# Layer norm moments by token on the partitions, sums behind the last slab, and an odd ramp that takes high halves first

**Trace summary.** How to read it: one execution, slowest core, us unless ns; L and a number is a source line. 1 busy time by engine, 2 the same in 40 slices (tenths; PEclk the granted TensorE clock), 3 DMA queues, 4 the chain that set the end, 5 groups by cost and what they waited for, 6 DMA issues and landing times.

```text
span 2627.1 us, 40216 instructions
## 1 busy us (share of the span) xinstructions
PE 2556.9 (97%) x14762; PEld 2499.2 (95%) x14762; DVE 1754.6 (67%) x2778; ACT 955.3 (36%) x1251; POOL 885.3 (34%) x584
## 2 busy tenths in 40 slices
PE   5899999999999999999999989999999999999997
PEld 1599999999999999999999989999999999999996
DVE  1357666667666666667643379999999999574213
ACT  1233333333333333334322254433333333463223
POOL 0010000001000000000344466666666666572444
PEclk7999999999999999999999999999999999999998
DMA  9775555556555555554444434334344444463332
GB/s 377 296 221 178 188 177 175 185 193 198 186 174 183 172 188 176 187 180 166 145 139 143 141 107 131 130 132 134 130 133 135 135 134 132 168 217 128 123 127 81
DMA packets 129645, 436.10 MB, mean 166 GB/s; under 512 B 16240, under 2 KB 26736, under 8 KB 129536
## 3 DMA queue, kind: packets, MB, share of 16 engines
q1 hardware_dynamic: 114336, 406.09, 45.6%
q0 software_dynamic: 5408, 12.81, 1.9%
q10 hardware_dynamic: 9792, 15.73, 1.7%
HBM read 423.03 MB, written 15.18 MB: 167 GB/s over the span
## 4 chain that ended last, share of the span: by engine, by line
PE 93%; DVE 3%; DMA 2%; ACT 1%; SPq 1%; issue 1%; POOL 0%; ACTq 0%; DVEq 0%; POOLq 0%
PE bank L467 30%; PE bank L469 29%; PE bank L468 29%; DMA map<-in_w_ada_dram 2%; PE bank L579 1%; PE bank L483 1%; DVE o_lo L1069 1%; DVE w_lo L369 1%; PE bank L561 1%; PE bank L522 0%; ACT w_hi L656 0%; PE bank L570 0%; SPq L411 0%; PE bank L562 0%; PE bank L494 0%
## 5 line engine op out<-in xcount | busy, mean ns | idle before, releaser
L467 PE MATMUL bank<-h_hi,w_hi 128*128 128x384 f32 x3584 | 1211.2, 338 | 10.1 <-DVE h_lo L908 9.1
L469 PE MATMUL bank<-h_hi,w_lo 128*128 128x384 f32 x3584 | 1200.1, 335 | 0.0
L468 PE MATMUL bank<-h_lo,w_hi 128*128 128x384 f32 x3584 | 1199.7, 335 | 0.0
L656 ACT ACTIVATE w_hi<-raw 128x1024 fp32r<-128x1024 f32 x576 | 597.2, 1057 | 806.7 <-PE bank L469 740.3
L369 POOL TENSOR_TENSOR w_lo<-raw,w_hi 128x1024 fp32r<-128x1024 f32 x247 | 603.2, 2458 | 563.2 <-ACT w_hi L656 560.9
L467 PEld LDWEIGHTS bank<-h_hi,w_hi 128*128 128x128 f32 x3584 | 674.6, 188 | 25.9 <-issue 19.8
L468 PEld LDWEIGHTS bank<-h_lo,w_hi 128*128 128x128 f32 x3584 | 674.8, 188 | 0.7
L469 PEld LDWEIGHTS bank<-h_hi,w_lo 128*128 128x128 f32 x3584 | 674.4, 188 | 0.0
L369 DVE TENSOR_TENSOR w_lo<-raw,w_hi 128x1024 fp32r<-128x1024 f32 x329 | 409.6, 1258 | 377.5 <-ACT w_hi L656 362.5
L1270 DVE SCALAR_TENSOR_TENSOR bank<-up,cw,bank 128x399 f32<-128x399 f32 x896 | 487.0, 626 | 0.0
L467 PE MATMUL bank<-o_hi,w_hi 128*128 128x384 f32 x1024 | 344.0, 336 | 3.8 <-DVE o_lo L1069 3.8
(11 more groups left out here) (151 smaller groups left out, 1373.2 us busy)
## 6 DMA issues: line engine op xcount, KB each, us to landing
raw<-in_w_in_even_dram SPq DMA_DIRECT2D x256, 512.0 KB, 4.1
raw<-in_w_in_odd_dram SPq DMA_DIRECT2D x192, 512.0 KB, 3.3
raw<-in_w_ada_dram SPq DMA_DIRECT2D x120, 512.0 KB, 4.1
map<-in_w_ada_dram SPq DMA_DIRECT2D x64, 512.0 KB, 15.4
raw<-in_w_out_even_dram SPq DMA_DIRECT2D x64, 512.0 KB, 3.4
raw<-in_w_out_odd_dram SPq DMA_DIRECT2D x64, 512.0 KB, 3.3
gates<-sg ACTq DMA_DIRECT2D x32, 192.0 KB, 2.3
lg<-gates ACTq DMA_DIRECT2D x32, 192.0 KB, 3.7
```

The source lines that it names most:

```text
L467: pe.matmul(out, w_hi[slot][:, t, :], hi[:, kk, :], start=(kk == 0), stop=False)
L468: pe.matmul(out, w_hi[slot][:, t, :], lo[:, kk, :], start=False, stop=False)
L469: mm = pe.matmul(out, w_lo[slot][:, t, :], hi[:, kk, :], start=False, stop=last)
L656: act.activation(w_hi[mine][:], raw[slot][:], ACT.Copy).then_inc(hi_ready, 1)
```

**Timings so far.**

| what | value |
|---|---|
| median of 3 runs | 2635.76 us (2633.23 to 2636.85) |
| the profiled execution | 2629.1 us, span 2627.1 us |
| TensorE busy | 2556.9 us, 97% |
| VectorE busy | 1754.6 us, 67% |
| ScalarE busy | 955.3 us, 36% |
| GpSimd busy | 885.3 us, 34% |
| mean granted TensorE clock | 0.986 of full speed |
| DMA | 436.10 MB, mean 166 GB/s |

**Reference program.**

```python
def layernorm(x, g, b):
    xf = x.astype(jnp.float32)
    mu = jnp.mean(xf, axis=-1, keepdims=True)
    var = jnp.mean(jnp.square(xf - mu), axis=-1, keepdims=True)
    y = (xf - mu) * lax.rsqrt(var + LN_EPS)
    return (y * g + b).astype(x.dtype)

for l in range(DEPTH):                       # DEPTH = 2: even layer, odd layer
    h_p = y_p * (1.0 + sc_c) + sh_c          # context tokens; h_s alike for the latent ones
    ...                                      # even: attention and short convolution; odd: conformer
    y_p = layernorm(ALPHA * y_p + gt_c * o_p, ln_g[l], ln_b[l])
    y_s = layernorm(ALPHA * y_s + gt_s * o_s, ln_g[l], ln_b[l])
```

**Change tried.** Both layer norms of `x` (`token_moments`, calls 0 and 2) are worked out with the tokens on the partitions. A tile is taken as the weights of three matmuls with one column of ones, which leaves three columns of 128 token sums in the spare part of the bank. Mean, variance, reciprocal and root are taken on 128x3 columns, and TensorE spreads mean and reciprocal root back over the partitions with three transposes each of a broadcast column. All these sums stand behind the last slab; GpSimd adds one tile more to them (`POOLED`). GpSimd gets its mean by a copy from the bank. The table of the root is loaded earlier, in the last pair of the projection, and in layer 0 ScalarE's split of slabs 2 and 3 now stands behind the root. The low half of each input tile comes one step earlier in VectorE's order. In the odd ramp the first three tiles are taken with both `h_hi` products of three slabs first, and the `h_lo` products behind them. In the output norm VectorE does the affine step of tiles 6, 11 and 15. The norm inside the odd layer (call 1) keeps its form.

```diff
--- before.py
+++ after.py
@@ -177,13 +177,15 @@
 for _t in range(KD):
     _body, _pair = (1, 3 + _t) if _t < 4 else (_t // 4 + 1, 1 + _t % 4) if _t < KD - 4 else (3, 6 + (_t > KD - 4))
     ADDED.setdefault((_body, _pair), []).append(_t)
-POOLED = KD - 2
+POOLED = KD - 1
 CALLS = (POOLED, KE - 2, POOLED)
 BEFORE = (0, KD, KD + KE)
 CLEARED = (1, 2 + POOLED, 3 + POOLED + KE - 2)
 CENTERED_BY_DVE = (0, 2, 4, 6, 8, 10)
 CENTERED_BY_POOL = tuple(t for t in range(KD) if t not in CENTERED_BY_DVE)
-LAST_ORDER = (0, 1, 2, 3, 4, 5, 6, 7, 8, 9, 10, 11, 12, 13, 14, 15)
+CENTERED_EARLY = (0, 2)
+AFFINE_BY_DVE = (6, 11, 15)
+AFFINE_BY_ACT = tuple(t for t in range(KD) if t not in AFFINE_BY_DVE)
 
 
 class Steps:
@@ -256,6 +258,7 @@
         total = placed("total", [T], F32, at)
         rstd = placed("rstd", [T], F32, at + T * 4)
         square = [placed(f"square{e}", [T], F32, at + (2 + e) * T * 4) for e in range(2)]
+        mean_col, square_col, var_col, rstd_col = (rstd[:, 4 * n:4 * n + 3] for n in range(4))
 
         part = placed("part", [2, CHUNK], F32, at)
 
@@ -343,6 +346,7 @@
         head_done = sem("head_done")
         skewed, bias_landed, cache_landed, bias_ready = (
             sem(n) for n in ("skewed", "bias_landed", "cache_landed", "bias_ready"))
+        affine_done = sem("affine_done")
         kv_stored, kt_free, y_stored = sem("kv_stored"), sem("kt_free"), sem("y_stored")
         osplit_top, osplit_ready = sem("osplit_top"), sem("osplit_ready")
         z_added, z_ready, x_scaled, total_ready = (sem(n) for n in ("z_added", "z_ready", "x_scaled", "total_ready"))
@@ -353,6 +357,8 @@
             sem(n) for n in ("u_ready", "pivot_ready", "pivot_applied", "energy_ready"))
         mean_taken, mean_known, context_ready = sem("mean_taken"), sem("mean_known"), sem("context_ready")
         inv_var_ready, rstd_ready = sem("inv_var_ready"), sem("rstd_ready")
+        sums_ready, mean_col_ready, mean_spread, rstd_spread = (
+            sem(n) for n in ("sums_ready", "mean_col_ready", "mean_spread", "rstd_spread"))
         un_ready, us_ready, mixed_ready = (sem(n) for n in ("un_ready", "us_ready", "mixed_ready"))
 
         def evicted(eng, ph, i, s):
@@ -435,8 +441,11 @@
                 for r, (_, s, _) in enumerate(OUT1.order):
                     load(OUT1, i, r, slab_of(OUT1, r, w_out_odd, i * 4 + s))
 
-            for n, t in enumerate(LAST_ORDER):
-                sp.wait_ge(x_ready, KD + n + 1)
+            for t in range(KD):
+                if t in AFFINE_BY_DVE:
+                    sp.wait_ge(affine_done, AFFINE_BY_DVE.index(t) + 1)
+                else:
+                    sp.wait_ge(x_ready, KD + AFFINE_BY_ACT.index(t) + 1)
                 sp.dma_start(yT[:, t, :], x[:, t, :]).then_inc(y_stored, 16)
             sp.wait_ge(y_stored, 16 * KD)
             sp.wait_ge(kv_stored, 32 * HEADS)
@@ -589,18 +598,41 @@
 
             def out_projection(ph, layer):
                 for i in range(ph.bodies):
-                    for k in range(ph.nw if i < ph.bodies - 1 else ph.nw - 1):
+                    for k in range(ph.nw):
                         slab(ph, i, k, o_hi, o_lo, (osplit_ready, KE * layer) if i == 0 and k % 4 == 0 else None)
                         if i == 1 and k == 2:
                             pe.wait_ge(z_added, 4 * layer + 1)
                             pivot_sum(x[:, 0, :])
                         if not layer and i == ph.bodies - 1 and k == 11:
                             turn_late()
-                slab(ph, ph.bodies - 1, ph.nw - 1, o_hi, o_lo, None, 0, SLAB_K // 2)
-                gathered(2 * layer)
-                last_blocks(2 * layer, x, (KD - 2,), KD, z_ready, KD * layer)
-                slab(ph, ph.bodies - 1, ph.nw - 1, o_hi, o_lo, None, SLAB_K // 2, SLAB_K)
-                last_blocks(2 * layer, x, (KD - 1,), KD, z_ready, KD * layer)
+                token_moments(2 * layer, x, KD * layer)
+
+            def token_columns(b, src, first, last):
+                for n in range(T // P):
+                    mm = pe.matmul(bank[b][:, T + n:T + n + 1], src[:, n * P:(n + 1) * P], ones[:, 0:1],
+                                   start=(first and n == 0), stop=(last and n == T // P - 1))
+                return mm
+
+            def spread(b, column):
+                for n in range(T // P):
+                    ins = pe.transpose(bank[b][:, n * P:(n + 1) * P], column[:, n:n + 1].to_broadcast([P, P]), eye)
+                return ins
+
+            def token_moments(call, src, count):
+
+                pe.wait_ge(total_ready, CLEARED[call] + CALLS[call])
+                token_columns(B_S1, total, True, False)
+                pe.wait_ge(energy_ready, CLEARED[call] + CALLS[call])
+                token_columns(B_S0, energy, True, False)
+                pe.wait_ge(z_ready, count + KD)
+                token_columns(B_S1, src[:, KD - 1, :], False, True).then_inc(sums_ready, 1)
+                pe.wait_ge(squared, BEFORE[call] + KD)
+                pe.wait_ge(square_used, BEFORE[call] + KD - 1)
+                token_columns(B_S0, square[(KD - 1) % 2], False, True).then_inc(square_used, 1)
+                pe.wait_ge(mean_col_ready, call // 2 + 1)
+                spread(B_S1, mean_col).then_inc(mean_spread, 1)
+                pe.wait_ge(rstd_ready, call + 1)
+                spread(B_S0, rstd_col).then_inc(rstd_spread, 1)
 
             def gathered(call):
 
@@ -625,7 +657,22 @@
             def ahead(k, t):
                 slab(ODD, 0, k, h_hi, h_lo, (h_ready, KD) if k in (0, 3) else None, t, t + 1)
 
-            for k, t in RAMP:
+            HIGH_FIRST = 3
+            for t in range(HIGH_FIRST):
+                pe.wait_ge(top_ready, KD + t + 1)
+                for k in range(3):
+                    if not t:
+                        odd, ready = ODD.low(0, k)
+                        pe.wait_ge(bank_free[ODD.bank(0, k)[0]], ODD.bank(0, k)[1])
+                        pe.wait_ge(lo_ready[odd], ready)
+                    slot, out = ODD.w(0, k) % RING, STRIP[ODD.bank(0, k)[0]][:, 0:T]
+                    pe.matmul(out, w_hi[slot][:, t, :], h_hi[:, t, :], start=(t == 0), stop=False)
+                    pe.matmul(out, w_lo[slot][:, t, :], h_hi[:, t, :], start=False, stop=False)
+                pe.wait_ge(h_ready, KD + t + 1)
+                for k in range(3):
+                    slot, out = ODD.w(0, k) % RING, STRIP[ODD.bank(0, k)[0]][:, 0:T]
+                    pe.matmul(out, w_hi[slot][:, t, :], h_lo[:, t, :], start=False, stop=False)
+            for k, t in RAMP[3 * HIGH_FIRST:]:
                 ahead(k, t)
             for k in range(6, ODD.nw):
                 slab(ODD, 0, k, h_hi, h_lo)
@@ -758,6 +805,8 @@
                                 advance(n)
                         for t in ADDED.get((i, pair), ()):
                             square_of(2 * layer, t, x, z_ready, KD * layer)
+                            if t == KD - 2:
+                                act.activation(rstd[:, T - 1:T], ones[:, 0:1], ACT.Sqrt)
 
                 for n in () if layer else STEPS_OF[-1]:
                     advance(n)
@@ -771,18 +820,17 @@
                     act.wait_ge(square_used, BEFORE[call] + t - 1)
                 act.activation(square[t % 2][:], src[:, t, :], ACT.Square).then_inc(squared, 1)
 
-            def root(call, to):
+            def root(call, to, inverse):
                 act.wait_ge(inv_var_ready, call + 1)
-                act.activation(to, rstd[:], ACT.Sqrt).then_inc(rstd_ready, 1)
+                act.activation(to, inverse, ACT.Sqrt).then_inc(rstd_ready, 1)
 
             def affine(layer, t):
                 g, b = (par_of(n)[:, layer * KD + t:layer * KD + t + 1] for n in ("ln_g", "ln_b"))
                 act.activation(x[:, t, :], x[:, t, :], ACT.Identity, bias=b, scale=g).then_inc(x_ready, 1)
 
             out_projection(OUT0, 0)
+            root(0, rstd_col, var_col)
             split_high(ODD, 0, 1)
-            act.activation(cond[:, 0, 0:1], ones[:, 0:1], ACT.Sqrt)
-            root(0, bank[B_S0][:, 0:T])
             for t in range(KD):
                 act.wait_ge(context_ready, t + 1)
                 act.activation(made[t % 3][:, TC:T], x[:, t, TC:T], ACT.Identity,
@@ -859,13 +907,12 @@
                 if n == NORM_FROM - 1:
                     for k in range(4):
                         gate_in(k)
-                    root(1, rstd_bank)
+                    root(1, rstd_bank, rstd[:])
                 odd_step(n)
 
             out_projection(OUT1, 1)
-            act.activation(cond[:, 0, 0:1], ones[:, 0:1], ACT.Sqrt)
-            root(2, bank[B_S0][:, 0:T])
-            for t in LAST_ORDER:
+            root(2, rstd_col, var_col)
+            for t in AFFINE_BY_ACT:
                 act.wait_ge(scaled, KD + t + 1)
                 affine(1, t)
 
@@ -1184,7 +1231,7 @@
 
             def moments(call, width, mean=None):
 
-                dve.wait_ge(mean_done, call + 1)
+                dve.wait_ge(mean_done, 1)
```

(53 more changed lines are left out.)

**Effect.** Run time stayed within half a per cent, down by 0.49%.

| | before | changed |
|---|---|---|
| median | 2636.31 us (2633.23 to 2637.86, 4 runs) | 2622.91 us (2619.35 to 2623.75, 4 runs) |
| ratio | | 0.9951, 95% interval 0.9939 to 0.9962 |
| span of the profiled execution | 2627.1 us | 2622.2 us |
| TensorE busy | 2556.9 us | 2559.2 us |

The kernel is 13.4 us faster, 10 to 16 us by the interval. The two profiled spans differ by only 4.9 us. The reason lies far ahead of the change: the first pivot sum of layer 0, a matmul by ones at a fixed place of TensorE's program, starts at 1326.5 us in the trace of before and at 1331.7 us in that of the changed kernel. The profiled execution of before, 2629.1 us, was shorter than every one of its timed runs. Another 0.4 us lies outside the span: the time of a run exceeds its span by 2.0 us in the kernel before and by 1.6 in the changed one.

A forecast was written before the change was run, and what follows sets the result against it. TensorE was taken as busy 97% of the span, so only its pauses at the two norms could be won. Tail 5 us plus odd layer 7 us made 12 us, 2635.8 to 2624 us, range 2619 to 2629.

The forecast's parts named there:

- The sum: Whole kernel: tail 5 us plus pause ahead of the odd layer 7 us, 12 us in all, 2635.8 to 2624.
- The slab: Last slab of the projection: with the gathered sums behind it instead of inside, 2.3 us are given back.
- The narrow moments: Tail norm: moments and reciprocal on three columns, about 0.2 us each; first scaled tile at 2608.4 instead of 2613.2, 4.8 earlier.
- the same cut: Ahead of the odd layer: the tail's cut brings VectorE's first scale from 1525.20 to near 1519.9.
- The affines: Output norm in the tail: three affines given to VectorE make it the pace, about 10.8 us, 0.3 won at most.
- so the lead lasts: Odd ramp: TensorE starts 6.6 us earlier and stays ahead, a tile costing it 1.56 us against VectorE's 1.37.
- The stall called hidden: Start of odd layer: GpSimd's slab split waits for ScalarE, 0.6 us of stall at tile 2, claimed hidden.
- The clock: Start of the odd ramp: TensorE's half clock of its first 5 us was said to stay.
- The way to the other side: Both norms: splits, narrow operations' latencies, low clock in the thin stretch and VectorE's affines give 2637 us; slower 0.02.

**Why the prediction was right in the sum and wrong in one stretch.**

**What made the kernel faster.** The traces are read in two stretches, each counted from VectorE's residual add of tile 14: to the pivot sum of the odd layer (75.1 us before, 69.7 after), and in the last layer to the end (27.6 before, 22.8 after). Two things at each norm made them shorter. First, the sums no longer stand in the middle of the last slab. With only that changed (two of the four pairs of wide matmuls moved behind the slab, the other two dropped because GpSimd adds tile 14), the kernel was 4.5 us faster (ratio 0.9983, interval 0.9973 to 0.9993), and the stretches were 2.6 and 2.4 us shorter. Second, mean, variance and reciprocal are taken on 128x3 columns. The changed kernel is another 2.8 and 2.4 us shorter, and with the old ramp, splits and affines put back 3.5 and 2.8. The single largest piece is VectorE's reciprocal, which fell from 2.55 to 0.18 us; the three wide operations ahead of it took 0.56 us each and take 0.16. With everything else of the change put back, except the order of VectorE's low halves, the kernel took 2622.91 us, the same as with all of it. That order was not tried by itself; it can bear on the first stretch only.

The Trainium skill, in "VectorE: DVE Perf Modes" (section "First, the fixed hardware budget"), says that the reciprocal is an iterative divide with a repeat count of 8. The trace agrees that it is dear by the element: 2.55 us for a 128x384 tile, where a plain operation on the same shape took 0.56.

**The sum.** 2624 us was forecast and 2622.91 measured, from 5 us in the tail and 7 us ahead of the odd layer. The stretches show 4.8 and 5.4 us, 10.2 together. The timed gain of 13.4 us has an interval of 10 to 16. Another 0.4 us lies between the time of a run and its span (2.0 us before, 1.6 after). Whether the 2.8 us that are left are real was not settled. The part ahead of the first pivot sum differed by up to 7.7 us between single executions of these kernels (1326.5 to 1334.2 us), and there is only one trace of the kernel before. Measured by the stretches the forecast of 12 us was 1.8 too high, nearly all of it ahead of the odd layer. The middle of the range was therefore hit in part by luck.

**The slab, right and 0.3 too small.** The forecast was 2.3 us given back by each uninterrupted slab. The add of the last tile came 2.6 us earlier in both layers. The 2.3 us had been counted to the start of the slab's next matmul (2603.71); the one behind it followed 0.47 us later and not 0.17, which was lost too:

```profile
2604.18 0.34 PE L468 MATMUL bank<-o_lo,w_hi 128*128 128x384 f32 x1
```

**The narrow moments, right in size, but the terms don't add up to it.** The first scale of the tail was forecast 4.8 us earlier. Counted from the add of tile 14 it came 5.1 us earlier (8.51 against 13.63). Slab 2.3, plus moments and reciprocal on columns 3.4, less two spreads of 0.9 and a copy of 0.56, is only 3.4 us; 4.8 comes out if one spread alone is subtracted. In the trace neither spread set the pace. The mean's ran beside the variance, the root's (0.90 us, at half clock; the mean's took 0.52) beside the copy and the two centrings, which VectorE did without a pause from the reciprocal to the first scale: the copy was on the path and cost 0.48 us. That the forecast was nearly right although its terms give less is luck in part. Ahead of the odd layer "the same cut" was taken as 5.3 us and not as 4.8; there the first scale came 5.9 us earlier (8.06 against 13.92), as only one tile is centred ahead of it.

**The affines, right that they win next to nothing.** At most 0.3 us was forecast for giving three affines to VectorE. From the first scale to the last affine it went from 11.18 to 11.07 us, 0.1 won, and from there to the end from 2.75 to 3.23 us, 0.5 lost: the last two tiles now end 0.1 us apart on two engines, and their stores leave together. With all 16 affines on ScalarE the tail was 22.5 instead of 22.8 us, and the way from the last affine to the end 2.8 us again. That the store loses by this closeness is a reading of the times and was not tried by itself.

**The step that failed: "so the lead lasts".** The forecast gave TensorE a ramp 6.6 us earlier and kept all of it, because 9 matmuls per tile cost 1.56 us and VectorE brings a tile each 1.37. The start was right, 7.0 us. The lead did not last. VectorE's chain has more in it than the tiles: it also splits slab 4 (1.22 us) ahead of the low half of tile 12, and it stood 0.87 us at tile 2. The low half of tile 12, the last that TensorE waits for, came 5.4 us earlier, and 5.4 us is what the stretch gained. TensorE caught up with it at tiles 11 and 12 and waited 2.44 us instead of 0.85; the trace of before had shown that it catches up there. With the old ramp alone put back TensorE started 0.8 us later, the wait at tile 11 was gone, and the stretch kept its 69.7 us. The rate at which tiles come was compared without asking where TensorE meets the chain again.

**The stall called hidden was not hidden.** GpSimd's centring waits for its split of slab 2, which waits for ScalarE's split, which now stands behind the root. This was forecast as 0.6 us at tile 2, off the path. It was 0.87 us and on the path, because the chain it delays is the one that TensorE waits for. With ScalarE's two splits back ahead of the root the wait was gone and the stretch fell by 0.9 us, from 69.66 to 68.75.

**The clock, right where it was named.** The half clock at the start of the ramp stayed: the granted clock was 0.50 for the first 4.8 us of the ramp before and for the first 4.6 after. The way to the other side had feared a low clock in the longer thin stretch. It came for the root's spread in the tail (0.90 us, where it took 0.54 at full clock in layer 0), hidden behind VectorE's copy and centrings.

**What to carry to other kernels.**

Where a reduction over partitions ends in a chain of small steps on a token vector, put the tokens on the partitions before the reciprocal: here 384 columns became 3, and with the spreads included each norm got some 2.4 to 2.8 us shorter. Put such thin TensorE work behind dense work and not inside it: with 24 such columns in mid-slab the kernel took 2634.35 us, next to nothing less than the 2635.41 of the kernel before. And when an earlier start is forecast, follow the producer to the place where the consumer meets it again: only what the producer itself gained is kept.

**What the runs showed of the hardware that was not expected.**

- TensorE's clock fell while the engine was never idle. With 24 single-column matmuls in the middle of the last slab (2.95 us in all) the granted clock was 1.00 (2.4 GHz) in their first 2.0 us and 0.50 (1.2 GHz) in their last 0.6 us and behind them. The kernel that had them there took 2634.35 us beside 2635.41 of the kernel before (ratio 0.9990, interval 0.9980 to 0.9999), although its moments were as narrow as those of the changed kernel.
- When it fell differed. In layer 0 of the same execution the columns ran at full clock to their end, and the last 6 matmuls of the slab at half. Behind the slab, in layer 0, they ran at full clock in the changed kernel, and in the kernel with all affines on ScalarE, which is the same up to there, the granted clock fell within them (0.54 between 1525.2 and 1525.8 us); the stretch there was 0.3 us longer.
- The wide sums in the same place did no such harm: in the kernel before, the granted clock stayed at 1.00, and the matmuls of the slab's second half stood 0.17 us apart again after the first.
- Single-column matmuls are not cheap. Six of them with their weights took 0.67 us at full clock, as long as two 128x384 matmuls by ones (0.65 us). The narrow form won nothing on TensorE; it won on VectorE.
